# Adding the last expert's rows with slot-matrix products on TensorE, and summing the third and fourth row sets in PSUM

## What was changed

The last expert's rows are no longer scattered. Earlier, at the place 5, GpSimd writes zeros to that expert's lines of `expert_rows`, and at the place 6 VectorE builds for each of four token tiles a 128x128 matrix with a one where a slot holds that token. Behind the last expert TensorE multiplies these matrices with `gated_y` into the eight PSUM banks, adds `X` (with the first two sets, which VectorE still adds) and then the third and fourth sets by products with the identity. The final norm reads the sums from PSUM. The loads of the third and fourth sets wait for the scatter of the place E - 2 and go tile by tile, and the gain of the final norm is loaded ahead of them.

```diff
@@ -62,6 +62,7 @@
 STATIC = 2
 PICKED = 3
 OVF_W = 4
+ADDED = 2
 TURNS = (0, 2, 1, 3)
 W_OUT_LATE = (3, 4, 5)
 W_OUT_EARLY = tuple(c for c in range(KT) if c not in W_OUT_LATE)
@@ -255,6 +256,16 @@
         gathered = scores[:, 0:HEADS // 2, :].rearrange("p h s -> p (h s)")
         gated_y = normed
+        def last_sel(t):
+
+            if t < 2:
+                return w_rt[:, :, :].rearrange("p k e -> p (k e)")[:, t * P:(t + 1) * P]
+            return normed[:, 0, 768 + (t - 2) * P:768 + (t - 1) * P]
+
+        lanes = normed[:, 1, 768:768 + P]
+        last_lines = normed[:, 1, 768 + P:770 + P].bitcast(I32)
+        no_rows = gathered[:, 768:1024]
+
         def ring(r, n=1):
             if r < PER:
@@ -276,12 +287,16 @@
         gain_final = ring(FINAL_AT)[:, 0, 0:D]
-        X_SUM, X_STD, X_R, A_STD, C_STD, H_SUM, H_STD, H_R, F_SUM, F_STD, F_R = range(0, 11 * TB, TB)
+        X_SUM, X_STD, X_R, A_STD, C_STD, H_SUM, H_STD, H_R, F_SUM, F_STD, F_R, LAST = range(0, 12 * TB, TB)
         def width(view, big):
             return view[:, 0:HALF * KT + (QUARTER * KT if big else 0)]
+
+        def totals(t):
+
+            return ps[:, 2 * t:2 * t + 2, :].rearrange("p b n -> p (b n)")
         B_GLU, B_BOTH, B_LIN, B_Y, B_T = 0, 1, 2, 4, 6
         ps_glu = ps[:, B_GLU:B_BOTH + 1, :].rearrange("p b n -> p (b n)")
@@ -335,6 +350,7 @@
         y_out = [sem(f"y_out{b}") for b in range(2)]
         rows_ovf, y_ovf = sem("rows_ovf"), sem("y_ovf")
         all_scattered = sem("all_scattered")
+        lanes_ready, last_ready, rows_zeroed, total_ready = sem("lanes_ready"), sem("last_ready"), sem("rows_zeroed"), sem("total_ready")
         yrow_in = [[sem(f"yrow{k}_in{t}") for t in range(TB)] for k in range(TOPK)]
         sum_ready, fstd_ready, fin_ready, out_written = sem("sum_ready"), sem("fstd_ready"), sem("fin_ready"), sem("out_written")
@@ -507,22 +523,35 @@
             y_dram_v = y_dram.rearrange("(t p k) n -> k p t n", p=P, k=TOPK)
-            def load_row(k):
-
+            def load_row(k, tiles=range(TB)):
+
+                for t in tiles:
+                    sp.dma_start(y_rows(k, t), y_dram_v[k][:, t, :]).then_inc(yrow_in[k][t], 16)
+
+            def load_gain():
+
+                sp.wait_ge(slot_used, USES * (last_in(FINAL_AT) + 1))
+                sp.dma_start(gain_final, g_final.partition_broadcast(P)).then_inc(gfinal_in, 16)
+
+            def load_late():
+
+                sp.wait_ge(rows_zeroed, 32)
                 for t in range(TB):
-                    sp.dma_start(y_rows(k, t), y_dram_v[k][:, t, :]).then_inc(yrow_in[k][t], 16)
+                    for k in range(ADDED, TOPK):
+                        load_row(k, [t])
             n_ovf = overflow_count(sp)
             with sp.If(n_ovf < 1):
-                for k in range(TOPK - 1):
+                for k in range(ADDED):
                     sp.wait_ge(slot_used, USES * (last_in(ROWS_AT + 2 * k + 1) + 1))
                     for b in range(2):
                         sp.wait_ge(y_out[b], scatters(b, E - TOPK + k))
                     load_row(k)
-
-            sp.wait_ge(slot_used, USES * (last_in(FINAL_AT) + 1))
-            sp.dma_start(gain_final, g_final.partition_broadcast(P)).then_inc(gfinal_in, 16)
+                load_gain()
+                for b in range(2):
+                    sp.wait_ge(y_out[b], scatters(b, E - 2))
+                load_late()
             def load_overflow(o, i):
                 e = sp.value_load(ovf_row[0:1, bass.ds(o * OVF_W, 1)], min_val=0, max_val=E - 1)
@@ -534,14 +563,14 @@
             def finish_overflow():
                 sp.wait_ge(all_scattered, 1)
-                for k in range(TOPK - 1):
+                for k in range(ADDED):
                     load_row(k)
+                load_gain()
+                load_late()
             overflow_blocks(sp, n_ovf, load_overflow, finish_overflow)
-            sp.wait_ge(all_scattered, 1)
-            load_row(TOPK - 1)
             for t in range(TB):
                 sp.wait_ge(fin_ready, t + 1)
                 sp.dma_start(out[0, t * P:(t + 1) * P, :], y_rows(0, t)).then_inc(out_written, 16)
@@ -1024,7 +1053,29 @@
                 pe.wait_ge(actT_ready, i * 2 + 2)
                 w2_product(True, 0, lambda k: slot(KT + k), B_Y)
-            overflow_blocks(pe, overflow_count(pe), overflow)
+            def all_evicted():
+
+                pe.wait_ge(all_scattered, 1)
+
+            overflow_blocks(pe, overflow_count(pe), overflow, all_evicted)
+
+            pe.wait_ge(last_ready, TB)
+            pe.wait_ge(y_ready, E)
+            for t in range(TB):
+                for half in range(2):
+                    rows = slice(half * HALF, (half + 1) * HALF)
+                    mm(ps[:, 2 * t + half, :], last_sel(t)[rows, :], gated_y[rows, 1, 0:512], start=True, stop=False)
+            for t in range(TB):
+                pe.wait_ge(sum_ready, (ADDED - 1) * TB + t + 1)
+                for half in range(2):
+                    mm(ps[:, 2 * t + half, :], ident[:, :], X[:, t, half * 512:(half + 1) * 512], start=False, stop=False)
+            for t in range(TB):
+                for k in range(ADDED, TOPK):
+                    pe.wait_ge(yrow_in[k][t], 16)
+                    for half in range(2):
+                        ins = mm(ps[:, 2 * t + half, :], ident[:, :], y_rows(k, t)[:, half * 512:(half + 1) * 512],
+                                 start=False, stop=(k == TOPK - 1))
+                ins.then_inc(total_ready, 1)
         @block.vector
@@ -1444,6 +1495,18 @@
                 dve.wait_ge(slots_in, 16 * 6)
                 v.tensor_scalar(slots[:, 2:4, :, 0:1], slots[:, 0:2, :, 0:1], 2, None, ALU.logical_shift_right).then_inc(tokens_ready, 1)
+            def last_tokens():
+
+                dve.wait_ge(slots_ready, 1)
+                dve.wait_ge(lanes_ready, 1)
+                own = stat[:, LAST:LAST + TB]
+                then(v.tensor_copy(own[:, 0:1], slots[:, 2 + HALVES, E - 1, 0:1]))
+                then(v.tensor_tensor(own[:, 0:1], own[:, 0:1], half_col[:, :], ALU.subtract))
+                for t in range(1, TB):
+                    then(v.tensor_scalar(own[:, t:t + 1], own[:, 0:1], -2.0 * P * t, None, ALU.add))
+                for t in range(TB):
+                    v.tensor_scalar(last_sel(t), lanes, own[:, t:t + 1], None, ALU.is_equal).then_inc(last_ready, 1)
+
             def elementwise(i, _parity):
                 clamped(i, BIG[i], USES * (w1_slot(i, KT - 1) + 1))
                 product(i, BIG[i])
@@ -1452,6 +1515,8 @@
                     list_tokens()
                 if i == 2:
                     overflow_table()
+                if i == 6:
+                    last_tokens()
             pick_third()
             list_entries()
@@ -1490,15 +1555,11 @@
                 dve.wait_ge(fstd_ready, t + 1)
                 v.reciprocal(stat[:, F_R + t:F_R + t + 1], stat[:, F_STD + t:F_STD + t + 1]).then_inc(dve_final, 1)
                 dve.wait_ge(dve_final, t + 1)
-                v.scalar_tensor_tensor(out=y_rows(0, t), in0=X[:, t, :], scalar=stat[:, F_R + t:F_R + t + 1], in1=gain_final,
+                v.scalar_tensor_tensor(out=y_rows(0, t), in0=totals(t), scalar=stat[:, F_R + t:F_R + t + 1], in1=gain_final,
                                        op0=ALU.mult, op1=ALU.mult).then_inc(fin_ready, 1)
             for t in range(TB):
-                add_row(TOPK - 1, t)
-                dve.wait_ge(sum_ready, (TOPK - 1) * TB + t + 1)
-                if t:
-                    last_norm(t - 1)
-            last_norm(TB - 1)
+                last_norm(t)
         @block.scalar
@@ -1772,8 +1833,8 @@
             load_sqrt()
             for t in range(TB):
-                act.wait_ge(sum_ready, (TOPK - 1) * TB + t + 1)
-                a.activation(y_rows(1, t), X[:, t, :], ACT.Square, accum_out=stat[:, F_SUM + t:F_SUM + t + 1]).then_inc(act_final, 1)
+                act.wait_ge(total_ready, t + 1)
+                a.activation(y_rows(1, t), totals(t), ACT.Square, accum_out=stat[:, F_SUM + t:F_SUM + t + 1]).then_inc(act_final, 1)
                 act.wait_ge(act_final, t + 1)
                 a.activation(stat[:, F_STD + t:F_STD + t + 1], stat[:, F_SUM + t:F_SUM + t + 1], ACT.Sqrt, scale=1.0 / D, bias=eps_col[:, :]).then_inc(fstd_ready, 1)
@@ -1955,6 +2016,14 @@
                 if 0 < i < E - 1:
                     pool.wait_ge(w2_begun, USES * i)
                     select(1 - parity, slice(i + 1, i + 2))
+                if i == 5:
+                    g.iota(lanes, [[2, P]], base=0, channel_multiplier=0, allow_small_or_imprecise_dtypes=True).then_inc(lanes_ready, 1)
+                    g.memset(no_rows, 0.0)
+                    for part in range(2):
+                        then(g.tensor_scalar(last_lines[:, part:part + 1], slots[:, HALVES, E - 1, 0:1], 2.0, float(part), ALU.mult, ALU.add))
+                    for part in range(2):
```

(5 more changed lines are left out.)

## The computation

```python
x = x + mix @ w_out[l]
h = rmsnorm(x, g_ffn[l])
# top-4-of-32 experts; each token's four gated rows are summed
act = clamped_swiglu(xb @ w1[e] + b1[e])
y_rows = act @ w2[e] + b2[e]
out = segment_sum(y_rows * row_gate[:, None], row_tok)[:n_tok]
x = x + out
return rmsnorm(x, g_final)
```

## Baseline

| | |
|---|---|
| median of 3 runs | 1217.02 us (1215.52 to 1218.39) |
| profiled execution: its time, its span | 1214.39 us, 1212.7 us |
| TensorE busy | 1162.1 us (96%) |
| VectorE, ScalarE, GpSimd busy | 308.2, 190.7, 179.8 us |
| DMA | 454.40 MB, mean 375 GB/s |

### Profiler output for the unedited kernel

One profiled execution on the slowest core, in us unless ns is written; L12 is line 12 of the kernel. 1 busy time (PEld: TensorE's weight loads), 2 busy tenths in 40 slices (PEclk: granted clock), 3 DMA queues, 4 the chain that ended last, 5 costly groups with the idle time before them and its releaser, 6 DMA issues. The chain is left out here.

```text
span 1212.7 us, 16574 instructions
## 1 busy us (share of the span) xinstructions
PE 1162.1 (96%) x7102; PEld 480.4 (40%) x7102; DVE 308.2 (25%) x492; ACT 190.7 (16%) x378; POOL 179.8 (15%) x251
## 2 busy tenths in 40 slices
PE   8999999999999999999999999999999999999980
PEld 5777786333333333333333333333333333333330
DVE  6588667421111111111111111111111111111117
ACT  5443612100110100001100000110000011000002
POOL 5300000521211111110111111111111101111000
PEclk9999999999999999999999999999999999999995
DMA  9602665999999999999999999999999999999996
GB/s 326 218 1 70 234 269 198 318 379 426 424 428 425 427 424 426 425 426 427 427 425 423 428 427 425 426 426 428 425 426 427 425 425 425 428 424 427 425 374 252
DMA packets 52236, 454.40 MB, mean 375 GB/s; under 512 B 13108, under 2 KB 14404, under 8 KB 27488
## 3 DMA queue, kind: packets, MB, share of 16 engines
q1 hardware_dynamic: 43760, 433.90, 86.4%
q0 software_dynamic: 7664, 17.05, 3.7%
q10 hardware_dynamic: 736, 2.36, 0.5%
HBM read 442.73 MB, written 15.12 MB: 378 GB/s over the span
## 5 line engine op out<-in xcount | busy, mean ns | idle before, releaser
L927 PE MATMUL ps<-ring_a,blockT 128*64 128x512 f32 x1088 | 240.6, 594 | 4.6 <-DMA ring_a<-in_w 4.6
L1416 DVE TENSOR_SCALAR glu_c<-ps 128x768 f32<-128x768 f32 (+1 forms) x32 | 26.9, 842 | 786.1 <-PE ps L934 498.0
L927 PEld LDWEIGHTS ps<-ring_a,blockT 128*64 128x64 f32 x1088 | 75.3, 137 | 159.2 <-issue 146.2
L953 PE MATMUL ps<-ring_a,actT 128*64 128x512 f32 x608 | 136.7, 596 | 0.0
L1895 POOL DMA_INDIRECT scores<-h_rows,slots x29 | 30.7, 1059 | 487.5 <-PE ps L885 486.6
L1705 ACT ACTIVATE blockT<-ps 128x512 f32<-128x512 f32 x29 | 17.3, 597 | 542.9 <-PE ps L885 542.9
L927 PE MATMUL ps<-ring_b,blockT 128*64 128x512 f32 x384 | 85.1, 594 | 2.9 <-DMA ring_b<-in_w 2.9
L1911 POOL DMA_INDIRECT expert_rows<-normed,slots x32 | 33.4, 1043 | 270.1 <-ACT normed L1734 269.8
L934 PE MATMUL ps<-ring_a,blockT 128*32 128x512 f32 x608 | 72.4, 615 | 0.0
L953 PEld LDWEIGHTS ps<-ring_a,actT 128*64 128x64 f32 x608 | 41.6, 136 | 76.2 <-issue 74.3
L927 PEld LDWEIGHTS ps<-ring_b,blockT 128*64 128x64 f32 x384 | 26.6, 137 | 57.6 <-issue 52.1
(11 more groups left out here) (328 smaller groups left out, 1254.9 us busy)
## 6 DMA issues: line engine op xcount, KB each, us to landing
ring_a<-in_w SPq DMA_DIRECT2D x116, 2048.0 KB, 32.2
ring_b<-in_w SPq DMA_DIRECT2D x38, 2048.0 KB, 31.0
ring_d<-in_w SPq DMA_DIRECT2D x19, 2048.0 KB, 34.6
ring_c<-in_w SPq DMA_DIRECT2D x19, 2048.0 KB
ring_a<-expert_rows SPq DMA_DIRECT2D x16, 512.0 KB, 18.4
ring<-in_w_in SPq DMA_DIRECT2D x8, 768.0 KB, 20.7
X<-in_x SPq DMA_DIRECT2D x8, 512.0 KB, 6.4
ring<-in_w_out SPq DMA_DIRECT2D x8, 512.0 KB, 5.0
```

Of the source, the lines that this page charges most:

```text
L927: ins = mm(ps[half * HALF:(half + 1) * HALF, b, :], x_of(k)[0], ring(r)[:, 0, at + half * 512:at + (half + 1) * 512], start=False, stop=(k ...
L953: ins = mm(ps[half * HALF:(half + 1) * HALF, bank, :], actT[:, s % 2 * W2_K + j, s // 2 * HALF:(s // 2 + 1) * HALF], ring(r)[:, 0, j * D + ...
L1416: v.tensor_scalar(width(glu_c, big), width(ps_glu, big), LIMIT, None, ALU.min).then_inc(glu_ready, 1)
```

## Expected

Weight stream and TensorE bound the kernel until the last gated rows; then 20.5 us of identity and 3.4 to 6.8 of slot products replace 22.0 us, end unchanged: about 3 us more, 1220.2 us, range 1217.6 to 1223.2.

## Timing with the edit

Change in run time: +0.36%.

| | before | with the change |
|---|---|---|
| median | 1215.38 us (20 runs, 1212.76 to 1218.39) | 1219.12 us (20 runs, 1216.27 to 1223.74) |
| ratio to before, 95% interval | | 1.0036 [1.0026, 1.0045] |
| the profiled execution's span | 1212.7 us | 1220.5 us |
| TensorE busy | 1162.1 us | 1189.6 us |

0.36% of 1215 us are 4.4 us more (3.2 to 5.5); the two medians differ by 3.7 us. The prediction was 1220.2 us in a range of 1217.6 to 1223.2, which is 3.2 us more (0.6 to 6.2) than the 1217.02 us, a median of three runs, that it started from.

The account below looks back on a forecast made before the run.

Parts of the forecast that it names:

- The price of a product: On TensorE behind the last expert: a full-width float32 product of 512 columns takes 0.88 us at most, 0.85 likely.
- The pairing of the slot products: On TensorE behind the gated rows: eight half-row slot products take 3.4 us if paired (held likelier), else 6.8 us.
- The start: Behind the last expert's gated rows, finished at 1184.56: the sum had no term for a wait before TensorE's added products.
- The parts that were to cost nothing: Extra work at experts 5 and 6 falls on waiting engines; late loads don't end last; the end stays 6.1 us.
- The sum: From the gated rows to the last sum: 23.9 to 27.3 us against 22.0, so 2 to 5 us more.
- The strongest way to the other side: On TensorE: a full-width product streams at 0.44 us, 32 take 14.1 us, time 1209 us; chance of faster 0.10.

## Review

### Why the prediction was right

**The main cause.** The change put 32 float32 products in series on TensorE between the last expert's gated rows (its `gated_y`) and the norm, and they take longer than what they replaced. Where TensorE starts them at once they take 24.7 us (3.70 us for the eight slot products, slot matrix by gated rows; 7.06 for the eight with `X`; 13.75 for the sixteen with the third and fourth sets; 0.14 of issue), where the scatter, the load and the additions took 22.0 us: 2.7 us more by the traces, 3.0 us (1.8 to 4.3) by the times, measured with TensorE's jump over its overflow blocks left out. That the price of these products is the loss was shown by giving the 24 with the identity bf16 operands, one record each, with all loads and waits in place: the last sum came 17.7 us behind the gated rows, 6.9 us sooner than with the float32 products that also started at once, and the kernel took 1211.01 us, 4.1 us less than before, ratio 0.9966 [0.9953, 0.9978].

**The price of a product: right.** The prediction took 0.85 us for a full-width float32 product of 512 columns, from the last expert's half-width products, which run two at a time. Measured: 20.81 us for 24, 0.87 us each. By the Trainium skill, page "FP8 and Floating Point Precision", section "TensorE Precision Notes", float32 goes through the array in four passes; the trace agrees as far as it shows, with two records of 0.43 us for each product where a bf16 product of 512 columns, queued in a row, took 0.23 us (twelve in 2.72).

**The pairing of the slot products: right, but only at the upper clock.** The prediction held it likelier that the products of 64 rows run two at a time, 3.4 us for eight. With the start in time they took 3.70 us. In the two profiled executions of the change they took 5.25 and 5.40 us, in part at the lower level of the granted clock (0.53 over the first 3.36 us of the one; 0.68 over 3.52 and 0.70 over 1.88 us of the other), after TensorE had been idle for 2.9 and 2.6 us. With twelve bf16 products queued into that time, or in three kernels with an idle time of only 0.9 us, the clock stayed at 1.00 and they took 3.70 us.

**The start: missed.** The sum let TensorE start at once. In both profiled executions of the change it started 2.18 and 1.90 us after the rows, which the profile puts under "issue". With the jump left out the start came 0.14 us after the rows; with 2.72 us of products queued ahead of the jump the wait came behind them, 2.40 us. In these three traces with the wait a packet of instructions landed at 1186.76, 1185.72 and 1188.12 us, and the first slot product came 1.6 us behind it each time; in two kernels that kept the jump and the read of the overflow count but had the packet moved earlier (the 24 products in bf16; the third set added by VectorE) there was no wait. So the wait goes with the fetch behind the jump, and not with the read of the count alone. That the packet is TensorE's is read from these times alone; the profile doesn't name its engine, and why it moved earlier in two kernels stays open. By the Trainium skill, page "Runtime: NRT & Kernel Launch", section "Instruction fetch mechanics", a taken branch to a target outside the instructions already loaded waits for a fetch by DMA; the trace agrees, with one packet of 0.02 MB on the queue of instructions in TensorE's idle time.

**The parts that were to cost nothing: right within a microsecond or so.** The loads of the third and fourth sets did not end last, the end behind the last sum stayed at 6.1 us, and without the jump the time differs from before by what the tail, from the gated rows to the last sum, gives alone (3.0 against 2.7 us). The zeroing and the slot matrices (nine VectorE operations, where the prediction counted eight) delayed nothing near their places: from the first expert's gated rows to the twenty-first's it took 593.8 us in all eight traces, with the change or a variant of it, and without. From there to the last expert's the six traces with the change or a variant of it took 0.2 to 1.5 us longer than the two without. The zeroing moves at most 64 rows of 4 KB while the DMA engines are full (share 1.01, 424 GB/s, from 385 to 400 us, where it is issued); by an estimate from these numbers that is 0.6 us of the time in which the experts' weights are loaded. The prediction set it against engines that wait, and not against the DMA, which doesn't. No run leaves the zeroing out alone, so this cause is not shown.

**The sum.** Expected were 23.9 to 27.3 us against 22.0, so 2 to 5 us more; measured were 4.4 us (3.2 to 5.5) and, a second time, 3.5 us (2.2 to 4.9). The tail that the sum described is the one that starts at once, 24.7 us, inside its range; the tails of the two profiled executions of the change, 28.25 and 28.1 us, lie above it, 6.2 us over before. So the mechanism was right, and the time stayed in its range although the late start had no term. The late start and the low clock make up 3.6 us of the 6.2, but leaving the jump out gained only 1.2 us by the medians, not clear of the noise. Whether the late start falls in each execution of the change or in some only was not settled; a start in time in a part of them would fit the medians. The granted clocks over whole executions fit that too: of 32 executions of the change six show 0.994 or 0.995 and took 1219.71 to 1222.06 us, both profiled ones among them, and five show 0.999 or 1.000 and took 1216.73 to 1218.92; with the jump left out none shows less than 0.996. But the clock falls at other places of the span as well, so this is a hint and no proof.

**The strongest way to the other side did not happen.** It was that a full-width product streams at half the price, 0.44 us, with a time of 1209 us. The products cost the full price, 0.87 us; where the 24 with the identity were made cheap with bf16 operands, the kernel took 1211.01 us, and the landing of the last load, 17.1 us behind the gated rows, ended last.

### What to carry to other kernels

An addition moved to TensorE as a product with the identity is not free because the engine is idle: in float32 it cost 0.87 us for 128x512, or 1.73 us for a tile that VectorE adds in 1.22 to 1.25 us. With the 24 products in bf16, which drops the lower 16 bits of each addend, it paid (4.1 us less than before). Whether it would pay in float32 with the products run before the last data arrive was not tried; here the products with `X` and with the third and fourth sets stood behind the slot products, and all of them behind the last expert. Moving work from one engine to another is to be priced with the wait that it turns into: with the third set added by VectorE again, 6.9 us of products saved became 3.7 us of idle TensorE and 3.1 us at a lower clock, and the kernel was still 1.7 us slower than before (0.2 to 3.0).

### What the runs showed of the hardware

- Behind a jump over code that isn't run TensorE waited 1.90, 2.18 and 2.40 us where a packet of instructions began to move within 0.3 us of the end of the queued products, and not at all where it had begun 2.1 us before that end (with the 24 identity products in bf16, and with the third set added by VectorE). The first product behind the jump came 1.6 us after the packet had landed in all three traces with the wait.
- After 2.9 us of idle TensorE the granted clock was 0.53 over 3.36 us in one profiled execution of the change; after 2.6 us in the other it was 0.68 over 3.52 us and 0.70 over the next 1.88. After 2.40 us, with bf16 products just before, it stayed at 1.00 over 3.70 us; after 3.7 us it was 0.50 over 3.5 us and 0.61 over the next 3.5.
- Eight float32 products of 64 rows by 128 columns, in the two halves of the array in turn and into different PSUM banks, took 3.70 us for 512 columns each: 0.46 us a product, about half the 0.87 us of a full one.
